# A mixture-of-experts stage in 42 passes in place of 52, with narrower blocks and skipped rows in the adding DMA

### What is the reference?

```python
scores = jax.nn.sigmoid((h @ w_router).astype(jnp.float32))
...
_, eidx = lax.top_k(jnp.where(emask, sel, -jnp.inf), TOP_K)      # 8 of 64 experts for a token
w = jnp.take_along_axis(scores, eidx, axis=1)
w = w / jnp.sum(w, axis=-1, keepdims=True) * ROUTED_SCALE
gates = jnp.einsum('tk,tke->te', w, jax.nn.one_hot(eidx, N_EXPERTS, dtype=jnp.float32)).astype(h.dtype)
hg = jnp.einsum('td,edf->tef', h, w_gate_e)
hu = jnp.einsum('td,edf->tef', h, w_up_e)
act = jax.nn.silu(hg) * hu * gates[..., None]
routed = jnp.einsum('tef,efd->td', act, w_down_e)
shared = (jax.nn.silu(h @ w_gate_sh) * (h @ w_up_sh)) @ w_down_sh
return routed + shared
```

### What does the change do?

The passes are built of blocks of 32, 64 or 128 columns, one width in a pass, for at most two experts. The slots of a rank now follow a list, 5,312 in all, in 42 passes of 128 columns (18 of them with four blocks of 32; one of the others has a single block of 64). An expert with 96 slots lies in three blocks of 32, which all multiply by the same weights. A slot without a token gets a number out of the bounds of both indirect DMAs; the adding one gets a list of row numbers of its own (`idx_a`), since each expert of a pass adds into one of two accumulators that is now chosen for each pass. The dump rows, the second copy of the token rows and the zero fill of the gaps between them are gone. The column tables for a pass (`valid`, `own_e`) come from eight small matmuls against a loaded constant. The copy of the transposed activations goes from VectorE to ScalarE.

```diff
+CAPACITY = [256, 192, 160, 160] + 4 * [128] + 18 * [96] + 34 * [64] + 4 * [32]
+
 def rank_capacity(r):
-    return 256 if r < SUPER else 128 if r < HEAVY else 64
+    return CAPACITY[r]

 def make_units():
...
+    full = lambda r, first: [(r, 0, 128, first)]
+    thirds = lambda r: [(r, 32 * n, 32, 32 * n) for n in range(3)]
+    mids, light, least = list(range(8, 26)), list(range(26, 60)), list(range(60, 64))
+    single = [[full(4, 0)], [full(1, 0), [(1, 0, 64, 128), (light.pop(0), 64, 64, 0)]], [full(5, 0)],
+              [full(2, 0), thirds(mids.pop(0)) + [(2, 96, 32, 128)]], [full(6, 0)],
+              [full(3, 0), thirds(mids.pop(0)) + [(3, 96, 32, 128)]], [full(0, 0), full(0, 128)], [full(7, 0)]]
+    split = [[thirds(mids.pop(0)) + [(r, 96, 32, 32 * h)] for h in range(2)] for r in [light.pop(0) for _ in range(6)]]
+    both = [[thirds(mids.pop(0)) + [(r, 96, 32, 0)]] for r in least]
+    pairs = [[[(r, 64 * h, 64, 0) for h, r in enumerate(light[n:n + 2])]] for n in range(0, len(light), 2)]
+    groups = []
+    for kind in (pairs, single, split, both):
+        groups += [((n + 0.5) / len(kind), g) for n, g in enumerate(kind)]
+    return [tuple(u) for _, g in sorted(groups, key=lambda x: x[0]) for u in g]
...
         def pool_scatter(pool, u):
...
-            pool.indirect_dma_start(sum_dram, bass.IndirectOffsetOnAxis(idx[:, u % IDX:u % IDX + 1].bitcast(U32), axis=0),
-                                    ys[u % 2], None, bounds_check=DUMP + P - 1, compute_op=ALU.add
+            pool.indirect_dma_start(sum_dram, bass.IndirectOffsetOnAxis(idx_a[:, u % IDX:u % IDX + 1].bitcast(U32), axis=0),
+                                    ys[u % 2], None, bounds_check=NACC * TT - 1, oob_is_err=False, compute_op=ALU.add
...
+        def act_turn(act, u):
+            act.wait_ge(s("pe_at"), NT + u + 1)
+            if u >= 2:
+                act.wait_ge(s("pe_down"), NT + u - 1)
+            nc.scalar.copy(actT[u % 2], bank[3][:, 0:256].rearrange("p (k t) -> p k t", k=2)).then_inc(s("d_at"), 1)
...
         def dve_unit(dve, u):
...
-            dve.wait_ge(s("pe_at"), NT + u + 1)
-            if u >= 2:
-                dve.wait_ge(s("pe_down"), NT + u - 1)
-            nc.vector.tensor_copy(actT[u % 2], bank[3][:, 0:256].rearrange("p (k t) -> p k t", k=2)).then_inc(s("d_at"), 1)
...
         def dve_meta(dve, u):
...
-            v.scalar_tensor_tensor(idx[:, b:b + 1], w[:, NE:NE + 1].bitcast(I32), keep_id[:, c:c + 1],
-                                   else_id[:, c:c + 1], ALU.bitwise_and, ALU.bitwise_or)
-            v.scalar_tensor_tensor(gate_cmp, iota_b[:, 0:NE], own, w[:, 0:NE], ALU.is_equal, ALU.mult,
+            v.scalar_tensor_tensor(idx[:, b:b + 1], w[:, NE:NE + 1], valid[:, u:u + 1], else_x[:, u:u + 1], ALU.mult, ALU.add)
+            v.scalar_tensor_tensor(idx_a[:, b:b + 1], w[:, NE:NE + 1], valid[:, u:u + 1], else_a[:, u:u + 1], ALU.mult, ALU.add)
+            v.scalar_tensor_tensor(gate_cmp, iota_b[:, 0:NE], own_e[:, u:u + 1], w[:, 0:NE], ALU.is_equal, ALU.mult,
                                    accum_out=gate[:, b:b + 1]).then_inc(s("d_meta"), 1)
...
-                for first in (0, ACC2):
-                    sp.dma_start(h2_dram[first + P * i:first + P * i + r_, :], h2row[0:r_, i, :]).then_inc(s("st_h2"), 16)
+                sp.dma_start(h2_dram[P * i:P * i + r_, :], h2row[0:r_, i, :]).then_inc(s("st_h2"), 16)
```

More of the change, by code:

```diff
@@ L65 @@
 HEAVY, SUPER = 32, 4
-ACC2 = 1024
-DUMP = 2 * ACC2
-JOBS = 48
+NACC = 2
+FAR = 8192
+JOBS = 52
 XM = 32
@@ L108, with make_accumulators @@
 IDX = 8
-def unit_column(u):
-    r, _, width, first = UNITS[u][0]
-    return (r if first == 0 else HEAVY + r) if width == 128 else HEAVY + SUPER + (r - HEAVY) // 2
+def make_accumulators():
+    used = [-1] * NACC
+    chosen = []
+    for u, tiles in enumerate(UNITS):
+        ranks = list(dict.fromkeys(t[0] for t in tiles))
+        free = sorted(range(NACC), key=lambda a: used[a])[:len(ranks)]
+        for a in free:
+            used[a] = u
+        chosen.append(dict(zip(ranks, free)))
+    name = {a: n for n, a in enumerate(sorted(range(NACC), key=lambda a: -used[a]))}
+    return [{r: name[a] for r, a in c.items()} for c in chosen]
+ACCS = make_accumulators()
 def lists_landed(u):
@@ L194, in kernel_program @@
         h2T = at(45760, KD * TT).rearrange("p (k t) -> p k t", k=KD)
[L195 to L199, removed]
+        FIN_AT = (SLOT_AT[4], SLOT_AT[5])
+        fin = [at(a, NT * D).rearrange("p (t d) -> p t d", t=NT) for a in FIN_AT]
+        gain_f = at(47872, D)
+        fin_sq = [at(SLOT_AT[4] + NT * D, D), at(SLOT_AT[5] + NT * D, D)]
+        NSEL = NE + 4 * NU
+        rank_mat, count_mat = arena[0:NE, 384:384 + NSEL], arena[0:NE, 64:192]
+        sel_ranks = arena[0:NE, 704:704 + NSEL]
         key_row, key_col, rank_col = arena[0:NE, 192:256], arena[0:NE, 256:257], arena[0:NE, 258:259]
@@ L243, in kernel_program @@
         order_f, order_i, cnt_s = cosf[:, 0:64], cosf[:, 64:128].bitcast(I32), cosf[:, 128:192]
-        pair_e, pair_cnt = cosf[:, 192:208], cosf[:, 208:224]
-        NCOL = HEAVY + SUPER + HEAVY // 2
-        valid = cosf[:, 224:224 + NCOL]
+        own_e, valid = cosf[:, 192:192 + NU], cosf[:, 192 + NU:192 + 2 * NU]
+        unit_row, unit_acc = mask_m[:, 0:NU], mask_m[:, 64:64 + NU]
+        gate_cmp = bbf[:, 448:512]
         xs0f = xs0[:].rearrange("p a g n -> p (a g n)")
[L248 to L252, removed]
+        else_x, else_a = xs0f[:, 0:NU], xs0f[:, 64:64 + NU]
+        gate, idx, idx_a = xs0f[:, 128:128 + IDX], xs0f[:, 136:136 + IDX].bitcast(I32), xs0f[:, 144:144 + IDX].bitcast(I32)
+        gate_o, idx_o, idx_ao = xs0f[:, 152:153], xs0f[:, 153:154].bitcast(I32), xs0f[:, 154:155].bitcast(I32)
+        n_more_i = xs0f[0:1, 156:157].bitcast(I32)
         lists = [prmf[:, 66 * b:66 * b + GW] for b in range(META)]
@@ L258, in kernel_program @@
         JP = JOBS // 2
[L259 to L263, removed]
+        job_e_i, job_row_i = at(JT + 592, JOBS).bitcast(I32), at(JT + 656, JOBS).bitcast(I32)
+        pair_je, pair_rem, pair_ok = at(JT + 720, JP), at(JT + 752, JP), at(JT + 784, JP)
+        job_else, job_else_a = at(JT + 816, JP), at(JT + 848, JP)
+        h2_dram = nc.dram_tensor("h2_rows", [TT, D], F32, kind="Internal").ap()
         tab = nc.dram_tensor("expert_lists", [TAB, GW], F32, kind="Internal").ap()
         tab_list = tab[0:NE * CAP, :].rearrange("(e c) w -> e c w", e=NE)
-        sum_dram = nc.dram_tensor("sum_rows", [DUMP + P, D], F32, kind="Internal").ap()
+        sum_dram = nc.dram_tensor("sum_rows", [NACC * TT, D], F32, kind="Internal").ap()
         qkv_dram = nc.dram_tensor("qkv_samples", [3, NS, 512], F32, kind="Internal").ap()
@@ L373, in moe_sync @@
             sync_weights(sp, 2)
-            sp.wait_ge(s("st_x"), 16 * (NT + 1))
+            sp.wait_ge(s("st_x"), 16 * NT)
             sp.wait_ge(s("d_h2"), NT)
@@ L377, in moe_sync @@
             sp.wait_ge(s("st_tab"), 16 * NT * TOPK)
-            sp.wait_ge(s("st_h2"), 32 * NT)
+            sp.wait_ge(s("st_h2"), 16 * NT)
             sp.wait_ge(s("pe_rt"), NT)
@@ L399, in moe_sync @@
                 r_ = rows_of(n_)
-                for buf, first in ((fin_a, 0), (fin_b, ACC2)):
-                    sp.dma_start(buf[n_][0:r_, :], sum_dram[first + P * i:first + P * i + r_, :]).then_inc(s(f"ld_tok{i}"), 16)
+                for a in range(2):
+                    sp.dma_start(fin[a][0:r_, n_, :], sum_dram[TT * a + P * i:TT * a + P * i + r_, :]
+                                 ).then_inc(s(f"ld_tok{i}"), 16)
             for n_, i in enumerate(LATE):
@@ L465, in moe_pool @@
                 pool_gather(pool, u)
-            pool.wait_ge(s("st_x"), 16 * (NT + 1))
+            pool.wait_ge(s("st_x"), 16 * NT)
             pool.wait_ge(s("st_sh01"), 32)
@@ L484, in pool_more @@
         def pool_more(pool, k):
-            settle(pool, "ov_dve", 4 * k + 2, 3 * k)
+            settle(pool, "ov_dve", 3 * k + 2, 3 * k)
             pool.indirect_dma_start(xg[0], None, h2_dram, bass.IndirectOffsetOnAxis(idx_o.bitcast(U32), axis=0),
[L487 to L490, removed]
+                                    bounds_check=TT - 1, oob_is_err=False).then_inc(s("ov_rows"), 16)
+            settle(pool, "ov_act", 5 * k + 5, 3 * k + 1)
+            pool.indirect_dma_start(sum_dram, bass.IndirectOffsetOnAxis(idx_ao.bitcast(U32), axis=0), ys[0], None,
+                                    bounds_check=NACC * TT - 1, oob_is_err=False, compute_op=ALU.add).then_inc(s("ov_rows"), 16)
             settle(pool, "ov_rows", 32 * k + 32, 3 * k + 2)
@@ L517, in act_unit @@
                 act_down(act, u - 1)
+            act_turn(act, u)
             if u + LISTS < NU:
@@ L527, in act_more @@
             nc.scalar.activation(sil[0], bank[2][:, 0:FE], ACT.Silu).then_inc(s("ov_act"), 1)
+            act.wait_ge(s("ov_pe"), 4 * k + 3)
```

(68 more changed lines are left out.)

49 lines of the change are left out of this document (17 added, 32 removed).

### What does the profiler show before the change?

How to read it: one execution, slowest core, us unless ns; L and a number is a source line. 1 busy time by engine, 2 the same in 40 slices (tenths; PEclk the granted TensorE clock), 3 DMA queues, 4 the chain that set the end, 5 groups by cost and what they waited for, 6 DMA issues and landing times.

```text
span 1156.8 us, 11769 instructions
## 1 busy us (share of the span) xinstructions
PE 1013.1 (88%) x3825; PEld 504.2 (44%) x3825; DVE 435.0 (38%) x1036; ACT 200.5 (17%) x401; POOL 261.6 (23%) x320
## 2 busy tenths in 40 slices
PE   5989987979888977899999979988999969997950
PEld 3564555556445533344444434433444424443420
DVE  6866467766936541223121212212122112221214
ACT  5150032312222211111111101111111101111112
POOL 2900056030300661021212112112021202222110
PEclk9989998989988988899999989999899979998995
DMA  9932020221353259699999999999999999999846
GB/s 330 407 148 74 1 73 1 91 67 74 109 206 126 74 227 415 258 356 367 380 368 380 367 386 383 366 381 380 373 375 349 377 379 353 340 371 369 293 87 225
DMA packets 72175, 308.98 MB, mean 267 GB/s; under 512 B 18529, under 2 KB 19585, under 8 KB 47153
## 3 DMA queue, kind: packets, MB, share of 16 engines
q1 hardware_dynamic: 48112, 261.07, 56.7%
q0 software_dynamic: 16256, 45.40, 16.2%
q10 hardware_dynamic: 7744, 1.73, 0.8%
HBM read 262.60 MB, written 55.79 MB: 275 GB/s over the span
## 4 chain that ended last, share of the span: by engine, by line
PE 68%; DMA 12%; DVE 8%; issue 6%; ACT 4%; POOL 2%; SPq 1%; POOLq 0%; DVEq 0%; ACTq 0%
PE bank L912 43%; PE bank L1839 20%; DMA sum_rows<-arena,xs 6%; PE bank L929 4%; DVE arena L1487 3%; DMA sum_rows<-arena 2%; POOL expert_lists L459 2%; DMA arena<-h_rows,xs 1%; PE bank L950 1%; DMA arena<-sum_rows 1%; ACT arena L1156 1%; ACT arena L1143 1%; DVE arena L1818 1%; DVE arena L1800 1%; DMA qkv_samples<-arena 1%
## 5 line engine op out<-in xcount | busy, mean ns | idle before, releaser
L912 PE MATMUL bank<-arena 128*128 128x512 f32 (+4 forms) x1890 | 630.2, 586 | 54.6 <-issue 34.2
L912 PEld LDWEIGHTS bank<-arena 128*128 128x128 f32 (+2 forms) x1890 | 249.2, 169 | 358.7 <-issue 343.6
L1839 PE MATMUL bank<-arena 128*128 128x512 f32 (+9 forms) x1208 | 308.3, 442 | 30.6 <-DVE arena L1487 8.3
L1839 PEld LDWEIGHTS bank<-arena 128*128 128x128 f32 (+4 forms) x1208 | 172.4, 191 | 160.0 <-issue 128.4
L449 POOL DMA_INDIRECT sum_rows<-arena,xs x52 | 81.7, 1571 | 497.8 <-DVE xs L667 301.0
L638 DVE SCALAR_TENSOR_TENSOR arena<-arena,xs,bank 128x256 f32<-128x256 f32 x52 | 34.7, 667 | 365.1 <-issue 326.6
L635 DVE COPY arena<-bank 128x512 f32<-128x512 f32 x52 | 36.0, 692 | 141.8 <-PE bank L912 130.8
L513 ACT ACTIVATE arena<-bank 128x256 f32<-128x256 f32 x52 | 20.0, 385 | 392.4 <-PE bank L912 287.3
L1487 DVE TENSOR_TENSOR arena<-arena 64x512 f32<-64x512 f32 (+8 forms) x79 | 69.6, 882 | 6.5 <-DMA arena<-o_samples 3.9
L440 POOL DMA_INDIRECT arena<-h_rows,xs x52 | 54.2, 1042 | 60.0 <-DVE xs L667 45.2
L929 PEld LDWEIGHTS bank<-ident,arena 128*128 128x128 f32 x416 | 47.3, 140 | 31.8 <-issue 28.0
(11 more groups left out here) (230 smaller groups left out, 513.4 us busy)
## 6 DMA issues: line engine op xcount, KB each, us to landing
arena<-in_w_gate_e SPq DMA_DIRECT2D x64, 1024.0 KB, 20.4
arena<-in_w_up_e SPq DMA_DIRECT2D x64, 1024.0 KB, 33.6
arena<-in_w_down_e SPq DMA_DIRECT2D x64, 1024.0 KB, 30.8
arena<-in_w_in SPq DMA_DIRECT2D x5, 2048.0 KB, 12.4
expert_lists<-arena SPq DMA_DIRECT2D x1, 8482.5 KB, 28.8
sum_rows<-arena SPq DMA_DIRECT2D x9, 512.0 KB, 26.2
arena<-in_x_prompt SPq DMA_DIRECT2D x8, 512.0 KB, 5.7
arena<-in_w_out SPq DMA_DIRECT2D x2, 2048.0 KB, 8.2
```

The source lines that it names most:

```text
L912: return nc.tensor.matmul(o, l, r, start=start, stop=stop, skip_group_check=True)
L1839: return nc.tensor.matmul(o, l, r, start=start, stop=stop, skip_group_check=True, **kw)
```

### How long did it take before?

| | |
|---|---|
| median of 3 runs | 1157.16 us (1156.03 to 1158.11) |
| the profiled execution's own time | 1158.64 us |
| its span in the profile | 1156.8 us |
| mean granted TensorE clock | 0.941 |
| TensorE matmul busy | 1013.1 us (88%) |
| VectorE, ScalarE, GpSimd busy | 435.0, 200.5, 261.6 us |
| DMA moved | 308.98 MB, mean 267 GB/s |
| DMA between 520 and 680 us | 373 GB/s, busy share of the 16 DMA engines 1.03 |
| the first pass's gate and up products start | 466 us |
| the last pass's down product ends | 1114 us |

### What happened to the run time?

Change in run time: -2.8%.

| | before | after |
|---|---|---|
| median of 4 runs | 1157.63 us (1156.03 to 1159.23) | 1127.22 us (1124.56 to 1128.02) |
| ratio, 95% interval | | 0.9723 (0.9698 to 0.9747) |
| span of the profiled execution | 1156.8 us | 1126.2 us |
| mean granted TensorE clock | 0.941 | 0.917 |
| first up product to last down product | 466.45 to 1114.49 us | 469.80 to 1085.87 us |

A forecast was written before the change was run, and what follows sets the result against it. The prediction took DMA bytes in the expert stage as the bound, with TensorE nearly as full before the change. It took 52 us of dropped added rows from 1157 us for 1105 us, and predicted 1106 us, range 1090 to 1128.

The forecast's parts named there:

- the sum: Whole kernel: 1157 us less one term, 52 us for added rows dropped in the expert stage, gives 1105 us.
- 2,496 rows skipped at 21 ns each, 52 us off: Expert stage adds: added rows fall from 6,656 to 4,160, and these 2,496 rows at 21 ns save 52 us.
- The price of a row, 21 ns: Expert stage adds: 132 us of GpSimd queue time, 2.7 us for 128 rows, taken as 21 ns a row.
- Fewer passes alone don't set the gain; DMA bytes do: Expert stage: DMA queues 99.4% full over 635 us, TensorE idle only about 39 us, so bytes set the gain.
- TensorE is no longer the bound: Expert stage: ten passes fewer take about 119 us off TensorE's 595 us, leaving some 500 us.
- Blocks side by side cost no more: Expert stage products: 64 quarter-width products run together in 1.9 us; 64-wide pairs cost no more per pass than full ones.
- The tail after the last weights, about 57 us, stays: End of the kernel: the time after the last weights, about 57 us, was to stay unchanged.
- Some lost to TensorE's clock: Expert stage: perhaps some time lost to TensorE's clock, as it waits for weights in most passes; no size given.
- The overflow loop: Behind the last pass: an expert exceeding its slots costs some 60 us a round, 1165 us after one; slower: 0.07.

### Why was the prediction right in its direction, and wrong in the worth of the skip?

The prediction was 1106 us, 1090 to 1128; the kernel takes 1127.22 us. The direction held. The gain is 30 us where the sum took 52 off. That the time lies inside the range, by less than 1 us, is owed to the width of the range: nearly half of the sum's one term, the worth of the empty rows skipped in the passes that stay, gave about nothing.

**The main cause: the gain came from the ten passes fewer, with what else the change does; the rows that the adds skip gave nothing, because the empty slots lay side by side.** The change as it stands takes 1127.2 us. With its empty rows added to a dump area in DRAM again it takes 1128.2 us, 32 us below the 1160.3 us of the kernel before measured beside it, so skipping 1,216 rows gave about 1 us. With the skip kept and the slots only laid out so that the empty ones stand on every fourth partition, it takes 1106.1 us: the same passes and the same rows, 21 us less. So it was where the empty rows stood. The reading that fits all runs is that each of the 16 DMA engines serves certain partitions: empty rows side by side relieve some engines, and a load of weights waits for the others. In the last 10 us in which weights land, they take 14.4% of the 16 engines, the work of 2.3, in the change as it stands, 27.8% with the empty slots on every fourth partition, and 59.2% when no rows are added. With the empty rows put back it is 19.7%, so the adds alone need not be what loads the engines unevenly.

Step by step:

- *"2,496 rows skipped at 21 ns each, 52 us off" failed.* The rows were counted as one sum over 16 engines. Of them 1,280 went with the ten passes, and 1,216 were empty rows in passes that stayed, 25.5 us by the same price. That second part came as 1 us. The share of GpSimd's queue did fall, from 24.3% of the time from 500 to 1050 us with the dump rows to 21.0%, but the weights took up only 1.1 points of this, and TensorE's wait for them was 86.4 us with the skip and 87.1 without: most of the share freed was idle time of engines, not time for weights. The 52-pass kernel showed the same: with only the skip put in it gained 5.6 us of the 52 that 2,496 rows are worth at 21 ns, though TensorE left it room down to 1108 us (its time with the adds left out).
- *The price of a row, 21 ns, was somewhat high.* With all rows added, the 42-pass kernel takes 85 us more than without adds: 15.8 ns for each of 5,376 rows. With the empty slots on every fourth partition it takes 63 us more, 15.1 ns for each of 4,160 rows. With the empty slots side by side, as the change has them, it pays 20 ns for a filled row.
- *"Fewer passes alone don't set the gain; DMA bytes do" held only in part.* All 128 add rows of a pass that is gone are gone, on whatever engines they lie, and with them went the change's whole gain. How the 32 us part into those 1,280 rows (20 us at 15.8 ns, 27 at the 21 ns of the prediction) and other work of ten passes, or the stores that went, was not separated.
- *"TensorE is no longer the bound" held.* Its wait for weights rose from 34.2 to 86.4 us, in 19 stretches, so not in most of the 42 passes, as was put. Without the adds the 52 passes stayed at 1107.85 us and the 42 passes went to 1043.47 us, so with the adds gone the change is worth 64 us; there TensorE has no wait for weights in the 52 passes and still 27 us in the 42.
- *"Blocks side by side cost no more" held* where TensorE did not wait. The 64 up products of a quarter-width pass took 7.0 us on the chain, 16 full-width ones 6.87. TensorE's products and transposes in the stage came to 545 us, where about 500 were put; some of it is the slower clock behind the waits (one stretch behind a wait had a granted clock of 0.66). By busy time a half-width pass had taken more before the change too: 172.1 us for 15 such passes, 11.5 each, against 10.7 for a full one.
- *"The tail after the last weights, about 57 us, stays" missed by some us:* the last weights landed at about 1105.8 us before and 1068.6 after, so the tail was 51 us and is 58. From the last down product to the end it took 42 us before and 40 after. *"Some lost to TensorE's clock"* held in kind: 0.941 to 0.917 over the whole program.
- *The overflow loop*, the rival for a slower kernel, did not cost the time: from the last down product to the end it takes no longer than before.

Two other suspects cost nothing: the two last passes, of one expert each, moved from the end to the middle of the order gave 1127.23 us, and the down product issued a pass earlier gave 1127.66 us.

The form of the cause was found in two tries. Empty slots spread over eight neighbouring partitions gave 1133.4 us, over four 1106.1 us. For a 1 MiB transfer to 128 partitions the Trainium skill (DMA: Bandwidth & Descriptors, The descriptor swizzle) states that an engine serves neighbouring partitions by fours; these two times agree with it. The trace doesn't name a packet's engine, and part of the 21 us may come from the gathers, which the same order evens.

### What carries over to other kernels?

A sum of DMA bytes over 16 engines can be worth far less than its time if the bytes don't leave all engines alike: when rows of an indirect DMA are skipped, lay the skipped ones out so that every engine loses its part, here every fourth partition (1127 to 1106 us). A falling queue share beside an unchanged time is the sign to look for: of the 3.3 points freed by the skip the weights took 1.1, and the rest showed as idle time of the DMA. Do the parts of a change alone: the run with the dump rows put back showed at once that the skip, which was to give half of the gain, gave about none.

### What did the runs show of the hardware?

- A row that is out of bounds is still a packet in the records: 36 adds from 500 to 1050 us with the skip show 1,049 more packets under 512 B than with dump rows (12,018 against 10,969), about 36 x 29, the empty rows of as many passes.
- An indirect add lands as late with its empty rows skipped (10.6 us) as with all 128 rows (10.6 us), and after 8.6 us with nearly none: the landing is no measure of the bandwidth that it takes.
- Where a filled row stands among the 128 partitions, with as many rows added and gathered, was worth 21 us of 1127 us.
- The end of the loads shows how evenly the engines were laden: in the last 10 us in which weights landed, their share of the 16 engines was 14.4% with the empty slots side by side, 19.7% with the empty rows added to dump rows, 27.8% with the empty slots on every fourth partition, and 59.2% without adds.
